# Low-rank weights chosen by direction on GpSimd in the mixer, and the late modulation rows one tile later in the projection

## The diff under test

In the mixer the low-rank activations are held once: the two masked copies are added up, and the bias row becomes 1.0. GpSimd makes, for each group, five versions of the weights, one for each piece of the chain whose direction is a matter of the core (`up_way`), as direction 0 times a 0/1 column plus direction 1 times the other; they use `m_l` as scratch. TensorE then does one product a piece. The weights have a load of their own, and the staging of `own_out` one buffer in place of two. In the projection, rows begin at tile 1 in place of tile 0, the third rows stand at tiles 6, 21, 24 and 27, the own tokens are loaded after tile 3's weights, and the mixer's constants are issued after row 6.

```diff
-EXTRA_ROWS = (5, 11, 17, 23)
+EXTRA_ROWS = (6, 21, 24, 27)
+OWN_LOADED_AFTER = 3
...
-            sync.dma_start(x, io["x_ext"]).then_inc(own_loaded, 16)
-            sync.dma_start(bias[:], io["b_ada"]).then_inc(bias_loaded, 16)
             for r in range(2, N):
                 for slot in range(2):
                     ws.load(sync, r, slot)
+                if r == OWN_LOADED_AFTER:
+                    sync.dma_start(x, io["x_ext"]).then_inc(own_loaded, 16)
+                    sync.dma_start(bias[:], io["b_ada"]).then_inc(bias_loaded, 16)
...
             own_constants()
-            mi.load_constants(pool, io)
             for m in range(SLOTS, N_LATE):
                 row(m)
+                if m == 6:
+                    mi.load_constants(pool, io, low_other)
...
-            rows_until = lambda r: min(N_LATE, 2 * (r + 1) + sum(at <= r for at in EXTRA_ROWS))
+            rows_until = lambda r: min(N_LATE, 2 * r + sum(at <= r for at in EXTRA_ROWS))
...
+WAY_A, WAY_PAIR0, WAY_PAIR1, WAY_PAIR2, WAY_B, WAYS = range(6)
+WAY_OF_CHUNK = (WAY_A, WAY_PAIR0, WAY_PAIR0, WAY_PAIR1, WAY_PAIR1, WAY_PAIR2, WAY_PAIR2, WAY_A)
...
-        LOW_PARTS = ((0, HALF_V, (0, 1)), (HALF_V, 512, (0, 1)), (512, 640, (0,)), (640, 768, (1,)), (768, NV, (0, 1)))
+        LOW_PARTS = ((0, TOK, WAY_A), (448, 512, WAY_A), (TOK, 192, WAY_PAIR0), (192, 320, WAY_PAIR1), (320, HALF_V, WAY_PAIR2),
+                     (HALF_V, 448, WAY_PAIR2), (768, NV, WAY_B))
+        PROMPT_PARTS = ((512, 640, 0), (640, 768, 1))
...
+            if n == 0:
+                pe.wait_ge(way_made, WAYS * (i + 1))
             for s in W_STACKS[n]:
...
-                for d in DIRS_OF[s]:
-                    last = pe.matmul(place, low[:, 0, d, s * P:(s + 1) * P], up[:, :, d, :],
-                                     start=(d == DIRS_OF[s][0]), stop=(d == DIRS_OF[s][-1]))
+                else:
+                    for c in chunks_of(s):
+                        way = up_way[:, WAY_OF_CHUNK[c], 0].rearrange("p a n -> p (a n)")
+                        last = pe.matmul(place[half(c % 2)], low[:, 0, c * TOK:(c + 1) * TOK], way, start=True, stop=True)
...
-            for t0, t1, dirs in LOW_PARTS:
-                for d in dirs:
-                    last = pe.matmul(aux_place(t0, t1), up[:, p, 2 + d, :], low[:, 1, d, t0:t1],
-                                     start=(d == dirs[0]), stop=(d == dirs[-1]))
+            for t0, t1, way in LOW_PARTS:
+                pe.matmul(aux_place(t0, t1), up_way[:, way, 1, p, :], low[:, 1, t0:t1], start=True, stop=True)
+            for t0, t1, d in PROMPT_PARTS:
+                last = pe.matmul(aux_place(t0, t1), up[:, 2 + d, p, :], low[:, 1, t0:t1], start=True, stop=True)
...
+        def choose_pool(pool, i):
+            if i:
+                pool.wait_ge(up_loaded, 16 * PAIRS * i)
+                wait_pe(pool, i - 1, "a1")
+            by_dir = up[:].rearrange("p (k d) a n -> p d k (a n)", d=2)
+            if i >= 2:
+                pool.wait_ge(mx_out, STEPS * (i - 1))
+            spare = m_l[:].rearrange("p u t -> p (u t)")
+            for way in range(WAYS):
+                to = up_way[:, way].rearrange("p k a n -> p k (a n)")
+                of = spare[:, way % 3 * 2 * W:(way % 3 + 1) * 2 * W].rearrange("p (k n) -> p k n", k=2)
+                pool.tensor_scalar(to, by_dir[:, 0], ways[:, 0, way:way + 1], None, ALU.mult).then_inc(way_part, 1)
+                if way >= 3:
+                    pool.wait_ge(way_made, WAYS * i + way - 2)
+                pool.tensor_scalar(of, by_dir[:, 1], ways[:, 1, way:way + 1], None, ALU.mult).then_inc(way_part, 1)
+                pool.wait_ge(way_part, 2 * (WAYS * i + way + 1))
+                pool.tensor_tensor(to, to, of, ALU.add).then_inc(way_made, 1)
...
             pool.wait_ge(ready, READY)
+            choose_pool(pool, 0)
             for k in range(2):
                 prepare_pool(pool, k, 0)
+            choose_pool(pool, 1)
             for i in range(N_GROUPS):
                 inverse_pool(pool, i, lambda k: prepare_pool(pool, k, i + 1) if i + 1 < N_GROUPS else None)
+                if i + 2 < N_GROUPS:
+                    choose_pool(pool, i + 2)
```

More of the change, by code:

```diff
@@ L492, with project @@
 PARTS_OF_QUAD, TILES_OF_QUAD = 4, 4
-EXTRA_ROWS = (5, 11, 17, 23)
+EXTRA_ROWS = (6, 21, 24, 27)
+OWN_LOADED_AFTER = 3
 SUM_AT, SPLIT_AT = 10, 22
-def project(nc, io, name, ws, tiles, x_hi, x_lo, mod, cond_rows, behind, mi, h_ext, even_ps):
+def project(nc, io, name, ws, tiles, x_hi, x_lo, mod, cond_rows, behind, mi, low_other, h_ext, even_ps):
     with ExitStack() as ctx:
@@ L796, in _ @@
         def _(dve):
-            rows_until = lambda r: min(N_LATE, 2 * (r + 1) + sum(at <= r for at in EXTRA_ROWS))
+            rows_until = lambda r: min(N_LATE, 2 * r + sum(at <= r for at in EXTRA_ROWS))
             for r in range(N):
                 if r == 8:
-                    mi.make(dve)
+                    mi.make(dve, low_other)
                 rows = range(rows_until(r - 1) if r else 0, rows_until(r))
@@ L831 @@
 LAST = NS - 1
-DIRS_OF = ((0, 1), (0, 1), (0, 1), (0, 1), (0,), (1,), (0, 1))
+DIR_OF_PROMPT = {4: 0, 5: 1}
 W_STACKS = ((0, 1, 2, 3), (4, 5, 6))
@@ L865 @@
 class MixerInputs:
-    CONSTS = 17
+    CONSTS = 18
     def __init__(self, nc, ctx):
@@ L875, in __init__ @@
         self.ends, self.stays, self.eps = sb("ends", 4), sb("stays", 4), sb("eps", 1)
-        self.low = sb("low", 2, 2, NV)
-        self.r_in, self.kv, self.up = sb("r_in", PAIRS, N_OUT), sb("kv", PAIRS, 2, NV), sb("up", PAIRS, 4, P)
+        self.low, self.ways = sb("low", 2, NV), sb("ways", 2, WAYS)
+        self.r_in, self.kv, self.up = sb("r_in", PAIRS, N_OUT), sb("kv", PAIRS, 2, NV), sb("up", 4, PAIRS, P)
         self.st = sb("st", 2, PAIRS, 2, HEAD)
@@ L880, in __init__, with load_constants @@
         self.group_loaded = nc.alloc_semaphore("mi_group")
-    def load_constants(self, pool, io):
+    def load_constants(self, pool, io, other):
         half = lambda f: slice(f * TOK, (f + 1) * TOK)
@@ L886, in load_constants @@
         const(self.kv[:, 0], io["dirs"])
-        const(self.low[:].rearrange("p k d t -> p (k d) t"), io["lora"].rearrange("n p t -> p n t"))
+        by_dir = io["lora"].rearrange("(k d) p t -> d p k t", d=2)
+        const(self.low[:], by_dir[0])
+        const(other[:], by_dir[1])
         for dst, src in ((self.ident, "ident"), (self.head_ones, "r_head_ones"), (self.par, "r_par"), (self.ends, "ends"),
@@ L898, in load_constants, with make @@
             const(self.masks[half(f)], io["r_masks"][0:TOK, 0:LEVELS_DONE + 1, 0:TOK])
-    MADE = 9
-    def make(self, dve):
+    MADE = 11
+    def make(self, dve, other):
         dirs, low = self.kv[:, 0], self.low
         dve.wait_ge(self.const_loaded, 16 * self.CONSTS)
-        for k in range(2):
-            dve.tensor_tensor(low[:, k], low[:, k], dirs, ALU.mult).then_inc(self.low_done, 1)
+        for d, of in enumerate((low, other)):
+            dve.tensor_tensor(of[:], of[:], dirs[:, d:d + 1, :].to_broadcast((P, 2, NV)), ALU.mult).then_inc(self.low_done, 1)
         dve.wait_ge(self.low_done, 2)
-        for k in range(2):
-            dve.tensor_copy(low[LORA:LORA + 1, k], dirs[LORA:LORA + 1]).then_inc(self.made, 1)
+        dve.tensor_tensor(low[:], low[:], other[:], ALU.add).then_inc(self.low_done, 1)
+        dve.wait_ge(self.low_done, 3)
+        dve.memset(low[LORA:LORA + 1], 1.0).then_inc(self.made, 1)
+        for way, first, step, last in ((WAY_A, 0, 1, 1), (WAY_PAIR0, CHUNKS[PAIR0][0], P, CHUNKS[OWN_A][0]), (WAY_B, CHUNKS[OWN_B][0], 1, CHUNKS[OWN_B][0] + 1)):
+            n = (last - first + step - 1) // step
+            dve.tensor_copy(self.ways[:, :, way:way + n], dirs[:, :, first:last:step]).then_inc(self.made, 1)
         dve.tensor_scalar(self.par[:, :, 2:3], self.par[:, :, 1:2], -1.0, 1.0, ALU.mult, ALU.add).then_inc(self.made, 1)
@@ L922, in load_first_group @@
             for dst, src in ((self.kv[:, p, 0], io["kv"][2 * p]), (self.kv[:, p, 1], io["kv"][2 * p + 1]),
-                             (self.up[:, p], io["w_low"][p]), (self.st[:, 0, p], io["state"][p])):
+                             (self.up[:, :, p], io["w_low"][p]), (self.st[:, 0, p], io["state"][p])):
                 pool.dma_start(dst, src).then_inc(self.group_loaded, 16)
@@ L965, in rwkv @@
         c_a, c_b = sb("c_a", PAIRS, 4), sb("c_b", PAIRS, 4)
-        picked = sb("picked", 2, PAIRS, 2, NO)
+        picked, up_way, ways = sb("picked", PAIRS, 2, NO), sb("up_way", WAYS, 2, PAIRS, P), mi.ways
         bank = ctx.enter_context(nc.psum_tensor("r_bank", [P, 6, 512], F32))
@@ L984, in rwkv @@
         o_out, o_added, sel_out, sel_in = sem("o_out"), sem("o_added"), sem("sel_out"), sem("sel_in")
-        own_stored = [sem(f"own_stored{n}") for n in range(2)]
+        own_stored, up_loaded, way_part, way_made = sem("own_stored"), sem("up_loaded"), sem("way_part"), sem("way_made")
         block = ctx.enter_context(nc.Block())
```

(42 more changed lines are left out.)

## What the kernel has to compute

```python
for d in range(N_DIR):
    w_log = -jax.nn.softplus(-(w0[d] + jnp.tanh(wd[d]) @ w_up[d])) - 0.5
    decay = heads(jnp.exp(-jnp.exp(w_log)))
    a = heads(jax.nn.sigmoid(a0[d] + ad[d] @ a_up[d]))
    kd = kh * (1 + (a - 1) * k_a.reshape(H_B, HEAD_DIM))
    o, S_fin = _wkv_scan(rh, decay, kd, vh, -kk, kk * a, S0[:, d], reverse=(d == 1))
```

## The kernel as it stood

| | before |
|---|---|
| time, median of 3 runs | 2526.04 us (2525.25 to 2528.75) |
| the profiled execution | 2542.07 us, its slowest core's span 2540.3 us |
| spans of the cores | 2514.3 to 2540.3 us |
| TensorE busy | 2236.2 us (88%) |
| VectorE busy | 1390.6 us (55%) |
| ScalarE busy | 706.2 us (28%) |
| GpSimd busy | 520.1 us (20%) |
| mean granted TensorE clock, core 0 | 0.943 |

### One profiled run, no edit

How to read it: one execution, slowest core, us unless ns; L and a number is a source line. 1 busy time by engine, 2 the same in 40 slices (tenths; PEclk the granted TensorE clock), 3 DMA queues, 4 the chain that set the end, 5 groups by cost and what they waited for, 6 DMA issues and landing times. The chain is left out here.

```text
span 2540.3 us, 60161 instructions; the slowest of 8 cores (2514.3 to 2540.3 us)
## 1 busy us (share of the span) xinstructions
PE 2236.2 (88%) x26970; PEld 1839.1 (72%) x26970; DVE 1390.6 (55%) x2433; ACT 706.2 (28%) x1146; POOL 520.1 (20%) x496
## 2 busy tenths in 40 slices
PE   4677899999995888989998877999988999999998
PEld 2457899999953788878887777999988844444444
DVE  4874899988652567567766741101013676444444
ACT  3232122212263655665566420020000111000001
POOL 0012301301001432433243310000000122322221
PEclk9888999999996999999999978999999999999999
DMA  8866677688861011011101008687877889999996
GB/s 260 256 215 201 239 268 270 229 293 279 270 219 40 19 49 51 16 39 52 51 6 49 8 7 279 216 290 275 278 251 251 295 292 337 335 332 333 334 331 234
DMA packets 110321, 511.35 MB, mean 201 GB/s; under 512 B 19008, under 2 KB 31824, under 8 KB 62064
## 3 DMA queue, kind: packets, MB, share of 16 engines
q1 hardware_dynamic: 68320, 246.46, 29.3%
q0 software_dynamic: 34160, 242.56, 28.6%
q10 hardware_dynamic: 7584, 18.48, 2.0%
HBM read 484.24 MB, written 23.22 MB: 200 GB/s over the span
## 5 line engine op out<-in xcount | busy, mean ns | idle before, releaser
L142 DVE CUSTOM_DVE_ANT_0 kvr_prod<-kvr_ada,cond_rows 128x2048 f32<-128x2048 f32 x128 | 322.2, 2517 | 31.2 <-DMA kvr_ada<-in_w_ada_rows 28.4
L2614 DVE CUSTOM_DVE_ANT_0 e_prod<-e_u,e_h_ps 128x1024 f32<-128x1024 f32 x160 | 195.3, 1221 | 253.4 <-DMA e_u<-in_u_tab,e_ids 222.4
L2407 PE MATMUL e_o_ps<-e_v,e_act 128*80 128x512 f32 x640 | 290.3, 597 | 0.6 <-DVE e_act L2604 0.6
L1617 POOL TENSOR_TENSOR r_m_l<-r_m,r_masks 128x768 f32<-128x768 f32 x80 | 157.7, 1972 | 333.2 <-PE r_bank L1173 157.9
L2407 PEld LDWEIGHTS e_o_ps<-e_v,e_act 128*80 128x80 f32 x640 | 96.5, 151 | 148.4 <-issue 138.5
L1507 DVE TENSOR_TENSOR r_xt<-r_xt,r_bank 128x768 f32<-128x768 f32 x80 | 81.6, 1021 | 194.4 <-PE r_bank L1167 194.4
L2397 PE MATMUL e_h_ps<-e_h_hi,e_pick_one 128*128 128x512 f32 x320 | 145.4, 455 | 37.8 <-DVE e_score L2614 28.5
L115 ACT ACTIVATE kvr_w_hi<-kvr_w_raw 128x1024 fp32r<-128x1024 f32 x64 | 67.7, 1060 | 378.4 <-PE kvr_even_ps L130 130.0
L1167 PE MATMUL r_bank<-r_xt,r_t_sb 64*64 64x64 f32 x4160 | 147.9, 227 | 27.6 <-ACT r_t_sb L1387 18.5
L1167 PEld LDWEIGHTS r_bank<-r_xt,r_t_sb 64*64 64x64 f32 x4160 | 136.6, 142 | 45.1 <-ACT r_t_sb L1387 29.2
L1387 ACT ACTIVATE r_t_sb<-r_bank 64x768 f32<-64x768 f32 (+1 forms) x160 | 137.4, 859 | 103.4 <-PE r_bank L1173 101.3
(11 more groups left out here) (412 smaller groups left out, 4875.8 us busy)
## 6 DMA issues: line engine op xcount, KB each, us to landing
own_w<-in_w_own SPq DMA_DIRECT2D x114, 1024.0 KB, 5.8
kvr_ada<-in_w_ada_rows POOLq DMA_DIRECT2D x64, 1024.0 KB, 7.6
kvr_w_raw<-in_w_kvr SPq DMA_DIRECT2D x64, 512.0 KB, 7.6
fr_rows<-in_w_ada_rows SPq DMA_DIRECT2D x20, 1024.0 KB, 10.1
s_kv<-kvr_out ACTq DMA_DIRECT2D x32, 416.0 KB, 6.9
fr_ada<-in_w_ada_early SPq DMA_DIRECT2D x12, 1024.0 KB, 12.3
r_kv<-s_kv SPq DMA_DIRECT2D x28, 416.0 KB, 3.8
kvr_ada<-in_w_kvr SPq DMA_DIRECT2D x10, 1024.0 KB, 9.6
```

The lines of the kernel that those rows point to most:

```text
L142: dve.tensor_tensor_reduce(prod, tile, cond_rows[:, g, :], 1.0, 0.0, ALU.mult, ALU.add, mod[:, m, g:g + 1]).then_inc(done, 1)
L1617: pool.tensor_tensor(m_l[:, batch(b)], m[:, batch(b)], masks[:, level, None, :].to_broadcast((P, count(b), TOK)), ALU.mult).then_inc(ml_do ...
L2407: last = pe.matmul(o_ps[0:NO, c, :], act_out[:, t % 2, first:first + NO], v[:, t % SLOTS, c * 512:(c + 1) * 512], start=(t == 0), stop=(t ...
L2614: dve.tensor_tensor_reduce(prod[:], u[:, t % SLOTS, half * HALF_D:(half + 1) * HALF_D], h_ps[:, half, :], 1.0, 0.0, ALU.mult, ALU.add, sco ...
```

## Expected

TensorE was taken to bound both stages, with holes left by other engines. Terms -12 +2 -14 -4 +3.5 +16 gave about -9 us, rounded up to -11 for a higher clock: 2515 us, range 2500 to 2533 us.

## Timing with the edit

The edit cost 0.80% of the run time.

The changed kernel takes 2546.91 us (median of 5 runs, 2545.41 to 2549.70); the kernel before takes 2526.04 us (5 runs, 2524.66 to 2528.83). The ratio is 1.0080, with a 95% interval of 1.0065 to 1.0095: it is 20.9 us slower. The prediction was 2515 us, faster. In some runs of the experiments the cores of one die had a lower granted clock and took some per cent longer; no ratio here uses them.

What follows compares the result with a forecast made beforehand.

Steps and rivals of the forecast that it cites:

- The projection, forecast at 12 us less: Projection: of some 25 us of TensorE holes from VectorE's waits at late rows, half recovered, 12 us.
- 2 us lost behind it: Projection's end: rows end a tile later and push back the r part's first loads, 2 us more.
- TensorE's calls, forecast at 3.3 us less a group: Mixer: decay call up to 1.8 us less, each of two rate calls 0.75 us less, some 3.3 us a group.
- Fifteen GpSimd operations at 1.06 us each, 16 us: Mixer, each group: fifteen GpSimd operations over 128x512 making the chosen weights, at 1.06 us each some 16 us.
- The later groups' choosing fits roughly into the 15.32 us: Mixer, later groups: GpSimd's operations fit roughly into its idle 15.32 us; 0.5 us each charged for slowed VectorE.
- 14 us less: Mixer: of some 3.3 us saved a group, 2 us counted for each of seven groups, 14 us less.
- 3.5 us more for the seven groups: Mixer, later groups: VectorE slowed beside GpSimd's operations, 0.5 us a group, 3.5 us more.
- The first group's preparation: Mixer, first group: TensorE's shorter calls save about 4 us, at its slow clock.
- the first choosing: Mixer's start: nothing hides GpSimd's operations for the first group, 16 us more before TensorE's first product.
- The 2 us added for a higher clock: Whole kernel: the sum of about -9 us was rounded up to -11 for the higher clock of a fuller start.
- the rival's 2535: Halves not side by side, projection holes only moved, first group's 16 us left: 2535 us; slower had 0.2.

## Looking back

### Why the prediction was wrong

The change is slower chiefly because the mixer can't start before GpSimd has chosen the first group's weights, that is, made their five versions: 22.15 us in which no other engine works. With that one choosing moved to VectorE, where it takes 5.4 us, the kernel took 1.0006 of the time before in place of 1.0080, and the gap before the mixer's first product fell from 34.3 to 17.5 us. The second cause is that TensorE's saving in the later groups, which was to pay for it, was eaten: with GpSimd's work for the seven later groups left out the mixer took 19.2 us less and the kernel 1.0014 of the time before.

Point by point:

- **The projection, forecast at 12 us less, with 2 us lost behind it.** Right in mechanism and a little small. VectorE no longer stands at late rows while the next tile's split waits; with this half alone the kernel took 0.9935 of the time before, 16.5 us less. The k and v tiles went from 491.0 to 475.8 us, and the r part stayed at 57.4 us, so the 2 us weren't lost.
- **TensorE's calls, forecast at 3.3 us less a group.** Right. The decay call, the products for four stacks of two chunks, went from 3.72 to 1.95 us: two products that fill half the columns each ran side by side. A rate call, the products of the rates for one pair, went from 2.95 to 2.27 us. That is 1.77 + 2 x 0.68, some 3.1 us. (Nine of the 13 chunks took two products before, and not seven: 9 x 64 columns are the 576 saved.)
- **Fifteen GpSimd operations at 1.06 us each, 16 us.** This step failed first, by size. The price came from one product with a broadcast operand; here ten of the fifteen are a tensor times a column, at 1.56 us each, and five are sums at 1.26 us. 10 x 1.56 + 5 x 1.26 is 21.9 us; measured, 22.15 alone and 24.6 us beside VectorE.
- **The later groups' choosing fits roughly into the 15.32 us that GpSimd idles before its mask operand, charged with 0.5 us a group against 2 us gained.** This step failed by the most. Even 16 us was over 15.32; 24.6 us is 9 us over. The stretch from the first step of the state chain (the steps that carry the scan's state from chunk to chunk, on VectorE and TensorE) to the next group's first inversion sum grew from 26.5 to 28.7 us. With two weights of five chosen, which ends in time, it returned to 26.6 us. The stretch ahead of it, where the choosing begins, grew from 16.1 to 16.7 us and stayed there as long as GpSimd chose anything. Together that is about the 2.6 us that the inversion stretch lost (42.9 to 40.3), and the choosing for the second group held the first inversion up by another 2.4 us (27.2 to 29.6). So the forecast's 14 us less, 3.5 us more for the seven groups became 5.5 us more in the mixer from its first transpose. The 14 us themselves were well sized: with the later choosing left out, the mixer from there took 682.6 us against 696.3 before the change.
- **The first group's preparation, from its first product to the first transpose, forecast at 4 us less.** Failed: it took 3.6 us more. Less is multiplied, but the granted clock was 0.57 where it had been 0.76 on the same core (0.52 against 0.74 on the mean of the cores). It was as low with the gap at 17.5 us, so a gap of 34 us isn't its condition; why the clock stayed low is open. With the later groups' choosing left out it took 49.5 us in place of 50.1, so 0.6 us is that choosing's.

The forecast's own terms for the mixer were -14, -4, +3.5 and +16, or +1.5 us; the mixer's half alone measured 32.6 us. Term by term against the traces, the projection was -10 against -15.2 us, the first choosing +16 against +22.3, the first preparation -4 against +3.6, and the later groups -10.5 against +5.5. The later groups are the largest miss, 16 us, and yet with that one put right the change would only have come out about even. The 2 us added for a higher clock had no sum behind them, and the start's higher clock (0.95 and 0.97 for 0.82 and 0.92) is already in the projection's 15.2 us. The range was too narrow by the forecast's own numbers: the first group's 16 us with no gain elsewhere are 2526 + 16 = 2542 us, above the rival's 2535 and the range's top of 2533, and no case had the later groups giving back theirs.

The Trainium skill ("SBUF — State Buffer", section "SBUF: two separate sides") says that a GpSimd operation and a VectorE operation with two SBUF inputs take a shared port in turns, and that the later one waits for the whole instruction. The traces agree: a pair of the chain's VectorE operations, each with two such inputs, takes 0.48 us alone, 2.29 us beside one mask product of 2.1 us, and 3.01 us beside two back to back. The Trainium skill ("GPSIMD Engine Reference", section "4.1 Engine selection") names VectorE for elementwise work and puts one-input operations of GpSimd near line rate. The first half holds here; the second doesn't: the product of one tensor with a column took 1.56 us on GpSimd, more than its two-input sum at 1.26 us, and 0.41 us on VectorE (2.07 us for five); the measurement decides.

### What to carry to other kernels

Work moved to an engine that is mostly idle is free only where something hides it: look for the first iteration, where nothing does, and price it in full there, or give it to the fastest idle engine. In the steady state compare its length with the idle stretch it must fit, by the price of the same kind of operation and not of a like one; what outlasts the stretch pushes the engine's own later work into its neighbours. A saving on the bounding engine counts only after the chain beside it has been checked for the new work.

### What the runs showed that was not expected

- A tensor times a per-partition column over 128x512 in fp32 takes GpSimd 1.56 us, a sum of two tensors 1.26 us, and the same column product VectorE 0.41 us: nearly four times as fast.
- Two VectorE operations over 128x64 that take 0.48 us alone took 2.29 us beside one GpSimd product, which was so before the change too, and 3.01 us beside two back to back; TensorE's wait behind them went from 3.13 to 3.81 us.
- Less work for TensorE went with a lower granted clock in the first preparation, 0.57 in place of 0.76, and 49.8 us in place of 45.9 on the same core.
